# Blocks of the matmuls' moving operands at a pitch of 1360 bytes instead of 1344 in a decoder layer on one Trainium2 core

## The chip, the core and the metric

The kernel runs on one core of a Trainium2 chip. The metric is the device time of one execution, in microseconds. Before the change it is 1842.74 us (median of 3 runs, 1842.59 to 1842.75).

## What is computed

One layer of a hybrid decoder on 336 tokens (16 meta tokens, 256 of the prompt, 8 sequences of 8 new ones), model width 2048, all in fp32:

```python
xn = rmsnorm(x, g_mix)
z = xn @ w_in + b_in          # q, k, v, gates, o, u, c, b, ga, gb
h, m_state = mlstm_fn(q, k, v, ig, lf)                      # 4 heads of 256
h_a = jax.nn.sigmoid(zo) * h
conv_out, conv_state = conv_fn(zc * zu, w_conv)             # width 3
y_b = zb * conv_out
merged = jax.nn.sigmoid(zga) * (h_a @ p_a) + jax.nn.sigmoid(zgb) * (y_b @ p_b)
x = x + merged @ w_o
u = jax.nn.relu(rmsnorm(x, g_ffn) @ w_up)                   # width 8192
x = x + (u * u) @ w_down
```

and a last rmsnorm. Nearly all the work is in the products with `w_in`, `p_a`, `p_b`, `w_o`, `w_up` and `w_down`.

## The kernel before

**Products.** Activations are kept transposed: 128 features on the partitions, tokens along the free dimension. A tile such as `x_high` is `[128, 16, 336]`: sixteen blocks of 128 features, one behind the other in every partition, each of T = 336 fp32 values (1344 bytes). This distance from one block to the next is the pitch. Weights come from memory in units of 4 x 128 rows by 256 columns (512 KB) into a ring of four slots, `raw`. ScalarE rounds a unit to float32r (`w_high`, L645), VectorE computes what the rounding lost (`w_low`, L1003). The activations are split in the same way, `x_high` and `x_low`, `u_high` and `u_low` and so on. `blocks` then issues, for each of 2 column blocks b of the unit and each of 4 feature blocks k, three matmuls: high weights by high activations, high by low, low by high. The weights are the stationary operand, loaded ahead of each matmul; one block of the activations is the moving operand. A unit is 24 matmuls, a group of four units fills two PSUM banks.

**Stages.** The input and its split; the convolution branch (`convolution`, moving operand `x`, tokens 14 to 336: 322 columns); the gates' product (`gates`, 336 columns); four heads (336 columns for k and v, 320 for q, b and o; beside them small products for the attention and the states); the merge (`x`, `h_a`, `y_b`); `w_o` (`merged`); then four rounds of `w_up` (`x`) and `w_down` (`u`). Where tokens start at 16, a moving operand is `x[:, k, 16:336]`, 320 columns that start 64 bytes into the block. The operands `u`, `merged`, `h_a` and `y_b` hold 320 columns from the block's start, although their blocks too have room for 336. Products whose moving operand is none of these tiles are few: the sums of keys, the states, the rows that are broadcast over the partitions (`rows_split`), transposes.

**Where the tiles lie.** Every tile starts where the one before it ends, rounded up to 32 bytes. In the built program `x_high`, `x_low`, `u_high`, `u_low` and the other tiles of moving operands start 128 bytes past a multiple of 256, and so do `w_high` and `w_low`, whose 128-column pieces are 512 bytes apart, so that all weights start at the same place modulo 256. `rows_split` starts 96 bytes past a multiple of 256, which is 32 past a multiple of 64, and its second piece (columns 512 to 720) too.

**Waits.** An engine waits on semaphores: `unit_used` (TensorE has used a ring slot), `high_done`, `low_done` (the split is done), `evacuated` (a PSUM group is free).

Of the kernel before, what the change touches and what calls it, by code (L numbers as in the profile page):

```python
# [25 lines left out]
F32 = mybir.dt.float32  # L26
F32R = mybir.dt.float32r
ALU = mybir.AluOpType
ACT = mybir.ActivationFunctionType
P = 128  # L30
# [7 lines left out]
UK = 4  # L38
GC = 256
GB = GC // P  # L40


def build(nc, x_prompt, x_sample, state_C, state_n, state_m, state_conv, meta, g_mix, w_in, b_in,
# [7 lines left out]
    CW = w_conv.shape[2]  # L51
# [5 lines left out]
    T = TP + TS  # L57
    TO = T - T0
    KB = D // P
    assert DK == GC and DV == GC and H * DV == CW == H * GC and D % (P * UK) == 0  # L60
    assert T <= 512 and TP % P == NMETA and TS <= P and TAPS == 3
    MW = H * DV
# [57 lines left out]
    with ExitStack() as ctx:  # L120
# [3 lines left out]
        def tile(stack, name, shape, dt=F32):  # L124
            return stack.enter_context(nc.sbuf_tensor(name, shape, dt))
# [3 lines left out]
        wh = tile(ctx, "w_high", [P, RING, UK, GC], F32R)  # L129
        wl = tile(ctx, "w_low", [P, RING, UK, GC], F32R)  # L130
        xT = tile(ctx, "x_T", [P, KB, T])
        xh = tile(ctx, "x_high", [P, KB, T], F32R)
        xl = tile(ctx, "x_low", [P, KB, T], F32R)
        ident = tile(ctx, "ident", [P, P])
        ones = tile(ctx, "ones", [P, P])
        rbc = tile(ctx, "r_bc", [P, T])
# [1 line left out]
        vecT = tile(ctx, "vec_T", [P, 3 * KB + TAPS * CW // P])  # L138
        VG, VF, VL, VC = 0, KB, 2 * KB, 3 * KB
# [31 lines left out]
        with ExitStack() as st:  # L171
# [3 lines left out]
            gws = tile(st, "gate_w_split", [P, KB, P], F32R)  # L175
# [56 lines left out]
        heads.close()  # L232

        with ExitStack() as st:
            mgh = tile(st, "merged_high", [P, KB, T], F32R)
            hah = tile(st, "h_a_high", [P, MW // P, T], F32R)
            hal = tile(st, "h_a_low", [P, MW // P, T], F32R)
            ybh = tile(st, "y_b_high", [P, CW // P, T], F32R)
            ybl = tile(st, "y_b_low", [P, CW // P, T], F32R)
            with ExitStack() as early:  # L240
                clast = tile(early, "conv_last", [(TAPS - 1) * (1 + NB), CW])
            mgl = tile(st, "merged_low", [P, KB, T], F32R)
        sga, sgb = tmp[:, :, 0:TO], sqacc[:]
        hT = sqacc
        with ExitStack() as st:
            uh = tile(st, "u_high", [P, KB, T], F32R)
            ul = tile(st, "u_low", [P, KB, T], F32R)
            yo = tile(st, "y_out", [P, 3, D])
            ur = tile(st, "u_relu", [P, GB, TO])
            uq = tile(st, "u_squared", [P, GB, TO])  # L250
# [3 lines left out]
        M = [ps[:, 4 + n, :] for n in range(4)]  # L254
        HEAD_ACC = [0, 1, 0, 1, 2]
        XBANKS = [ps[:, 4:6, :], ps[:, 6:8, :]]
# [35 lines left out]
        s_xl = sem("x_low_ready")  # L292
# [329 lines left out]
        def _(act):  # L622
            a = nc.scalar
# [42 lines left out]
            def x_high(k0, k1):  # L666

                for k in range(k0, k1):
                    act.wait_ge(s_xtr, k // 2 + 1)
                    a.activation(xh[:, k, :], XBANKS[k // 2 % 2][:, k % 2, 0:T], ACT.Copy,  # L670
                                 scale=vecT[:, VG + k:VG + k + 1]).then_inc(s_xh, 1)

            def first_split(half):
# [96 lines left out]
            with act.Fori(0, H) as h:  # L770
# [13 lines left out]
                for p in range(UH):  # L784
# [10 lines left out]
                    if p == 5:  # L795
                        act.wait_ge(s_x, h + 1)
                        for n, ((k0, nk), (q0, nq, off)) in enumerate(zip(KT, QT)):
                            ins = a.activation(E[0:nk, off:off + nq], E[0:nk, off:off + nq], ACT.Exp, scale=-1.0,
                                               bias=acol[0:nk, n, ds(h, 1)])
# [7 lines left out]
                    if p == 9:  # L807
# [7 lines left out]
                        for n in range(2):  # L815
                            ins = a.activation(kst[:, n, :], M[1][0:SK, DK * n:DK * n + DK], ACT.Copy,
                                               scale=wklow[:, n, ds(h, 1)])
# [89 lines left out]
            with act.Fori(0, NMG // 2) as jj:  # L907
                for pair in range(2):
# [7 lines left out]
                    for b in range(GB):  # L916
                        ins = a.activation(xh[:, ds(GB * j + b, 1), T0:T], xT[:, ds(GB * j + b, 1), T0:T], ACT.Copy,
                                           scale=vecT[:, ds(VF + GB * j + b, 1)])
# [69 lines left out]
        def _(dve):  # L988
            v = nc.vector
# [28 lines left out]
            def x_low(k0, k1):  # L1018

                for k in range(k0, k1):  # L1020
                    dve.wait_ge(s_xh, k + 1)
                    v.scalar_tensor_tensor(xl[:, k, :], XBANKS[k // 2 % 2][:, k % 2, 0:T], vecT[:, VG + k:VG + k + 1],
                                           xh[:, k, :].bitcast(F32), ALU.mult, ALU.subtract).then_inc(s_xl, 1)

            def x_plain(quarter):

# [225 lines left out]
            with dve.Fori(0, H) as h:  # L1252
# [8 lines left out]
                for p in range(UH):  # L1261
# [4 lines left out]
                    if p == 4:  # L1266
# [3 lines left out]
                        for n, ((k0, nk), (q0, nq, off)) in enumerate(zip(KT, QT)):  # L1270
                            m = mask[0:nk, q0 - k0:q0 - k0 + nq] if n < 2 else tmask[:]
                            ins = v.scalar_tensor_tensor(E[0:nk, off:off + nq], bc[0:nk, q0:q0 + nq],
                                                         acol[0:nk, n, ds(h, 1)], m, ALU.max, ALU.add)
# [19 lines left out]
                    if p == 9:  # L1293
# [5 lines left out]
                        for n in range(2):  # L1299
                            ins = v.scalar_tensor_tensor(kst[:, n, :], M[1][0:SK, DK * n:DK * n + DK],  # L1300
                                                         wkcol[0:SK, 2 + n, ds(h, 1)], kst[:, n, :].bitcast(F32),
                                                         ALU.mult, ALU.subtract)
# [236 lines left out]
        def _(pe):  # L1539
            def product(out, lhsT, rhs, start=True, stop=True):  # L1540
                return pe.matmul(out, lhsT, rhs, start=start, stop=stop)  # L1541
# [48 lines left out]
            def gates():  # L1590

                pe.wait_ge(s_ghl, 4)
                for k in range(KB):
                    product(M[3][:, 0:T], gws[:, k, :], xh[:, k, :], start=k == 0, stop=False)
                    ins = product(M[3][:, 0:T], gws[:, k, :], xl[:, k, :], start=False, stop=k == KB - 1)
                ins.then_inc(s_gp, 1)

            def blocks(s, acc, rh, rl, kb, c0, first, last, ks=range(UK), bs=range(GB)):
# [101 lines left out]
            with pe.Fori(0, H) as h:  # L1700
                for p in range(UH):
# [48 lines left out]
                    if p == 18:  # L1750
# [5 lines left out]
                        for e in range(GB):  # L1756
# [7 lines left out]
                            for n in (1, 2):  # L1764
                                (k0, nk), (q0, nq, off) = KT[n], QT[n]
                                pe.matmul(out[:, q0 - T0:q0 - T0 + nq], vt[0:nk, n - 1, c], E[0:nk, off:off + nq],  # L1766
                                          start=False, stop=False, skip_group_check=True)
# [187 lines left out]
```

## Time and profile before

| | |
|---|---|
| Median of 3 runs | 1842.74 us |
| The profiled execution's own time: its span from first to last instruction | 1840.9 us |
| TensorE (PE) busy | 1830.1 us |
| VectorE busy | 948.7 us |
| ScalarE busy | 708.3 us |
| Granted TensorE clock, mean | 0.999 |

The span is 1.8 us below the median of the runs, which is the time around the instructions. Matmuls are pipelined: the profile gives each a duration from its first read to its last write, and the next one starts long before it ends. What a matmul costs in a dense stream is the distance between two starts. "Idle before" counts only stretches in which no matmul was in flight.

### The profile page before, as it was taken

The numbers are of one execution on the slowest core, as the hardware profiler recorded it, in microseconds if no ns is written. First come the engines' busy times: TensorE is split into PE (matmuls) and PEld (weight loads), VectorE is DVE, ScalarE is ACT, GpSimd is POOL, SyncE is SP. The second block draws the span as 40 slices with busy tenths as digits, with TensorE's granted clock in tenths as the row PEclk, the third lists the DMA queues.
The fourth block names the chain that finished last, engine by engine and source line by source line (L and its number), as shares of the span: only waits on it lengthen the run. The fifth ranks groups of instructions, "written<-read, shape, count | busy, mean of one in ns | idle before, by whom it ended". The sixth has DMA issues, their size and how long they took to land.

```text
span 1840.9 us, 33605 instructions
## 1 busy us (share of the span) xinstructions
PE 1830.1 (99%) x12561; PEld 1826.5 (99%) x12561; DVE 948.7 (52%) x1078; ACT 708.3 (38%) x863; POOL 40.9 (2%) x87
## 2 busy tenths in 40 slices
PE   9999999999999999999999999999999999999998
PEld 8999999999999999999999999999999999999998
DVE  6665656565644444445565544454445544455543
ACT  6444454545433333333433333333223333333433
POOL 2001000000100000000000000000000000000000
PEclk9999999999999999999999999999999999999999
DMA  8555667685654554544454444444444544444442
GB/s 230 149 137 184 190 194 218 190 229 172 189 151 145 152 150 146 150 156 150 137 159 150 148 148 150 151 145 159 149 148 138 158 150 151 148 154 149 137 158 93
DMA packets 293652, 292.86 MB, mean 159 GB/s; under 512 B 10742, under 2 KB 291222, under 8 KB 293608
## 3 DMA queue, kind: packets, MB, share of 16 engines
q1 hardware_dynamic: 282260, 282.12, 50.6%
q10 hardware_dynamic: 11044, 9.81, 1.6%
q8 instruction: 29, 0.48, 0.1%
q0 software_dynamic: 304, 0.34, 0.1%
q14 instruction: 15, 0.12, 0.0%
HBM read 280.05 MB, written 12.17 MB: 159 GB/s over the span
## 4 chain that ended last, share of the span: by engine, by line
PE 99%; DMA 0%; SPq 0%; issue 0%; ACT 0%
PE ps L1541 97%; DMA x_tok<-in_x_prompt_dram 0%; PE ps L1879 0%; PE ps L1563 0%; PE ps L1696 0%; PE ps L1697 0%; PE ps L1766 0%; PE ps L1768 0%; SPq L414 0%; PE ps L1759 0%; SPq L416 0%; PE ps L1760 0%; PE ps L1762 0%; PE ps L1814 0%; PE ps L1747 0%
## 5 line engine op out<-in xcount | busy, mean ns | idle before, releaser
L1003 DVE TENSOR_TENSOR w_low<-raw,w_high 128x1024 fp32r<-128x1024 f32 x511 | 619.2, 1224 | 589.4 <-ACT w_high L645 586.3
L645 ACT ACTIVATE w_high<-raw 128x1024 fp32r<-128x1024 f32 x511 | 533.0, 1056 | 670.5 <-PE ps L1541 663.6
L1541 PE MATMUL ps<-x_low,w_high 128*128 128x320 f32 (+2 forms) x2432 | 753.9, 310 | 0.0
L1541 PE MATMUL ps<-x_high,w_low 128*128 128x320 f32 (+2 forms) x2432 | 751.5, 309 | 0.0
L1541 PE MATMUL ps<-x_high,w_high 128*128 128x320 f32 (+2 forms) x2432 | 750.9, 309 | 0.2 <-ACT w_high L677 0.2
L1541 PEld LDWEIGHTS ps<-x_high,w_high 128*128 128x128 f32 x2432 | 456.7, 188 | 1.0 <-issue 0.6
L1541 PEld LDWEIGHTS ps<-x_high,w_low 128*128 128x128 f32 x2432 | 457.5, 188 | 0.0
L1541 PEld LDWEIGHTS ps<-x_low,w_high 128*128 128x128 f32 x2432 | 456.5, 188 | 0.1
L1541 PE MATMUL ps<-u_low,w_high 128*128 128x320 f32 x1024 | 317.2, 310 | 0.0
L1541 PE MATMUL ps<-u_high,w_low 128*128 128x320 f32 x1024 | 315.8, 308 | 0.0
L1541 PE MATMUL ps<-u_high,w_high 128*128 128x320 f32 x1024 | 314.1, 307 | 0.0
L1541 PEld LDWEIGHTS ps<-u_high,w_low 128*128 128x128 f32 x1024 | 193.0, 189 | 0.0
L1541 PEld LDWEIGHTS ps<-u_high,w_high 128*128 128x128 f32 x1024 | 192.4, 188 | 0.0
L1541 PEld LDWEIGHTS ps<-u_low,w_high 128*128 128x128 f32 x1024 | 192.1, 188 | 0.0
L1541 PE MATMUL ps<-merged_low,w_high 128*128 128x320 f32 x256 | 79.3, 310 | 0.0
L1541 PE MATMUL ps<-merged_high,w_low 128*128 128x320 f32 x256 | 78.9, 308 | 0.0
L1541 PE MATMUL ps<-merged_high,w_high 128*128 128x320 f32 x256 | 78.5, 307 | 0.0
L935 ACT ACTIVATE u_high<-u_squared 128x640 f32 (+1 forms) x32 | 23.7, 740 | 140.2 <-DVE u_squared L1467 140.2
L1541 PEld LDWEIGHTS ps<-merged_high,w_low 128*128 128x128 f32 x256 | 48.3, 189 | 0.0
L1541 PEld LDWEIGHTS ps<-merged_high,w_high 128*128 128x128 f32 x256 | 48.1, 188 | 0.0
L1541 PEld LDWEIGHTS ps<-merged_low,w_high 128*128 128x128 f32 x256 | 48.0, 188 | 0.0
L1504 DVE TENSOR_TENSOR x_T<-ps,x_T 128x640 f32 (+1 forms) x31 | 25.6, 825 | 42.1 <-PE ps L1541 42.1
(317 smaller groups left out, 1151.7 us busy)
## 6 DMA issues: line engine op xcount, KB each, us to landing
raw<-in_w_in_dram SPq DMA_DIRECT2D x175, 512.0 KB, 3.8
raw<-in_w_up_dram SPq DMA_DIRECT2D x128, 512.0 KB, 3.9
raw<-in_w_down_dram SPq DMA_DIRECT2D x128, 512.0 KB, 3.4
raw<-in_w_o_dram SPq DMA_DIRECT2D x32, 512.0 KB, 3.5
C_state<-in_state_mlstm_C_dram SPq DMA_DIRECT2D x16, 512.0 KB, 6.7
raw<-in_state_mlstm_C_dram SPq DMA_DIRECT2D x16, 512.0 KB, 4.0
out_dram<-C_state ACTq DMA_DIRECT2D x8, 1024.0 KB, 7.6
raw<-in_p_a_dram SPq DMA_DIRECT2D x16, 512.0 KB, 4.3
```

Source lines behind the costliest of these rows:

```text
L645: a.activation(wh[:, s % RING], raw[:, s % RING], ACT.Copy).then_inc(high_done, 1)
L935: a.activation(uh[:, ds(GB * j, GB), 0:TO], uq[:], ACT.Copy).then_inc(s_uh, 1)
L1003: v.tensor_tensor(wl[:, s % RING], raw[:, s % RING], wh[:, s % RING].bitcast(F32), ALU.subtract).then_inc(low_done, 1)
L1504: v.tensor_tensor(x2, ACC[pair][:, :, 0:TO], x2, ALU.add).then_inc(evacuated, 1)
L1541: return pe.matmul(out, lhsT, rhs, start=start, stop=stop)
```

## The change

All blocks of the tiles that serve as moving operands get room for 340 values instead of 336, four of which are never touched. The pitch is 1360 bytes. The slices that had taken a whole block are now written `0:T`. Blocks that started at multiples of 64 bytes (at 0, 64, 128 and 192 modulo 256 in turn) now start at sixteen different multiples of 16 modulo 256 in turn. The starts of the tiles themselves move by multiples of 128 bytes.

```diff
+PITCH = 340
...
-        xh = tile(ctx, "x_high", [P, KB, T], F32R)
-        xl = tile(ctx, "x_low", [P, KB, T], F32R)
+        xh = tile(ctx, "x_high", [P, KB, PITCH], F32R)
+        xl = tile(ctx, "x_low", [P, KB, PITCH], F32R)
...
-            mgh = tile(st, "merged_high", [P, KB, T], F32R)
-            hah = tile(st, "h_a_high", [P, MW // P, T], F32R)
-            hal = tile(st, "h_a_low", [P, MW // P, T], F32R)
-            ybh = tile(st, "y_b_high", [P, CW // P, T], F32R)
-            ybl = tile(st, "y_b_low", [P, CW // P, T], F32R)
+            mgh = tile(st, "merged_high", [P, KB, PITCH], F32R)
+            hah = tile(st, "h_a_high", [P, MW // P, PITCH], F32R)
+            hal = tile(st, "h_a_low", [P, MW // P, PITCH], F32R)
+            ybh = tile(st, "y_b_high", [P, CW // P, PITCH], F32R)
+            ybl = tile(st, "y_b_low", [P, CW // P, PITCH], F32R)
...
-            mgl = tile(st, "merged_low", [P, KB, T], F32R)
+            mgl = tile(st, "merged_low", [P, KB, PITCH], F32R)
...
-            uh = tile(st, "u_high", [P, KB, T], F32R)
-            ul = tile(st, "u_low", [P, KB, T], F32R)
+            uh = tile(st, "u_high", [P, KB, PITCH], F32R)
+            ul = tile(st, "u_low", [P, KB, PITCH], F32R)
...
-                    product(M[3][:, 0:T], gws[:, k, :], xh[:, k, :], start=k == 0, stop=False)
-                    ins = product(M[3][:, 0:T], gws[:, k, :], xl[:, k, :], start=False, stop=k == KB - 1)
+                    product(M[3][:, 0:T], gws[:, k, :], xh[:, k, 0:T], start=k == 0, stop=False)
+                    ins = product(M[3][:, 0:T], gws[:, k, :], xl[:, k, 0:T], start=False, stop=k == KB - 1)
```

TensorE's instructions, their order and their sizes are the same in both. The only instructions that the change adds are an address computation or two in the loop after `w_o`, where `x_high` and `x_low` are written anew: two on ScalarE, and on VectorE those seen here (each twice in the program's text). VectorE, in the first half of that loop, before:

```order
L1427 TENSOR_TENSOR x_T<-ps,x_T 128x2x320
L1428 REGISTER_ALU
L1430 TENSOR_TENSOR sq_acc<-sq_acc,tmp 128x640
L1433 ISA
L1433 SCALAR_TENSOR_TENSOR x_low<-x_T,vec_T,x_high 128x320
L1433 ISA x2
L1433 SCALAR_TENSOR_TENSOR x_low<-x_T,vec_T,x_high 128x320
```

The same place now:

```order
L1428 TENSOR_TENSOR x_T<-ps,x_T 128x2x320
L1429 REGISTER_ALU
L1431 TENSOR_TENSOR sq_acc<-sq_acc,tmp 128x640
L1434 ISA x2
L1434 SCALAR_TENSOR_TENSOR x_low<-x_T,vec_T,x_high 128x320
L1434 ISA x2
L1434 REGISTER_ALU
L1434 SCALAR_TENSOR_TENSOR x_low<-x_T,vec_T,x_high 128x320
```

One ISA and one REGISTER_ALU came in, since 680 values per pair of blocks take one step more to compute than 672; nothing moved.

## Rows read from the trace of the kernel before

**Rows 1.** The page: span, parts 1, 2 and 4 (the chain that ended last).

```profile
span 1840.9 us, 33605 instructions
PE 1830.1 (99%) x12561; PEld 1826.5 (99%) x12561; DVE 948.7 (52%) x1078; ACT 708.3 (38%) x863; POOL 40.9 (2%) x87
PEclk9999999999999999999999999999999999999999
PE 99%; DMA 0%; SPq 0%; issue 0%; ACT 0%
```

**Rows 2.** Waits of the whole span: who waited for whom, total, times, longest.

```profile
ACT w_high L645 <- PE ps L1541: 663.6, 296, 5.6
DVE w_low L1003 <- ACT w_high L645: 586.3, 336, 2.9
...
PE ps L1549 <- POOL ident L539: 1.6, 1, 1.6
PE ps L1563 <- DMA x_tok<-in_x_prompt_dram: 1.2, 1, 1.2
...
PE ps L1541 <- ACT w_high L677: 0.2, 1, 0.2
```

**Rows 3.** Page part 5, the product line by operands: count, busy us, mean ns.

```profile
L1541 PE MATMUL ps<-x_low,w_high 128*128 128x320 f32 (+2 forms) x2432 | 753.9, 310 | 0.0
...
L1541 PE MATMUL ps<-u_low,w_high 128*128 128x320 f32 x1024 | 317.2, 310 | 0.0
L1541 PE MATMUL ps<-u_high,w_low 128*128 128x320 f32 x1024 | 315.8, 308 | 0.0
L1541 PE MATMUL ps<-u_high,w_high 128*128 128x320 f32 x1024 | 314.1, 307 | 0.0
...
L1541 PE MATMUL ps<-merged_low,w_high 128*128 128x320 f32 x256 | 79.3, 310 | 0.0
```

**Rows 4.** Timeline of a w_down stage: start, duration in us; starts 12 matmuls apart.

```profile
1099.76 0.31 PE L1541 MATMUL ps<-u_high,w_high 128*128 128x320 f32 x1
...
1101.52 0.31 PE L1541 MATMUL ps<-u_high,w_high 128*128 128x320 f32 x1
...
1103.27 0.31 PE L1541 MATMUL ps<-u_high,w_high 128*128 128x320 f32 x1
```

**Rows 5.** Tile u_high: durations in ns, min/median/max.

```profile
L1541 PE MATMUL ps<-u_high,w_high x1024: 303/307/312, 1041.0 to 1826.1; 128*128 128x320 f32 x171
L1541 PE MATMUL ps<-u_high,w_low x1024: 305/308/309, 1041.3 to 1826.4; 128*128 128x320 f32 x171
```

**Rows 6.** Groups by form, TensorE: other widths and other moving operands.

```profile
L1541 PE MATMUL ps<-x_high,w_high 128*128 128x336 f32 x256 | 81.3, 318 | 0.0
L1541 PE MATMUL ps<-x_high,w_low 128*128 128x336 f32 x256 | 81.2, 317 | 0.0
L1541 PE MATMUL ps<-x_low,w_high 128*128 128x336 f32 x256 | 81.0, 316 | 0.0
L1541 PE MATMUL ps<-x_low,w_high 128*128 128x322 f32 x256 | 78.6, 311 | 0.0
L1541 PE MATMUL ps<-q_T,k_T 128*128 128x256 f32 x16 | 4.1, 380 | 0.0
L1541 PE MATMUL ps<-q_T,k_T 128*128 128x144 f32 x16 | 2.6, 286 | 0.0
L1541 PE MATMUL ps<-rows_split,chosen_head 128*128 128x512 f32 x4 | 1.6, 392 | 0.0
L1541 PE MATMUL ps<-rows_split,chosen_head 128*128 128x208 f32 x4 | 1.0, 258 | 0.0
```

**Rows 7.** Writers of the moved tiles on ScalarE and VectorE, tile u_high.

```profile
L935 ACT ACTIVATE u_high<-u_squared x32: 738/740/742, 944.8 to 1716.4; 128x640 f32 x30, 128x640 fp32r<-128x640 f32 x2
L1469 DVE TENSOR_TENSOR u_low<-u_squared,u_high x32: 824/826/828, 945.6 to 1717.3; 128x640 f32 x30, 128x640 fp32r<-128x640 f32 x2
```

More of the change, by code:

```diff
@@ L669, in x_high @@
                     act.wait_ge(s_xtr, k // 2 + 1)
-                    a.activation(xh[:, k, :], XBANKS[k // 2 % 2][:, k % 2, 0:T], ACT.Copy,
+                    a.activation(xh[:, k, 0:T], XBANKS[k // 2 % 2][:, k % 2, 0:T], ACT.Copy,
                                  scale=vecT[:, VG + k:VG + k + 1]).then_inc(s_xh, 1)
@@ L1021, in x_low @@
                     dve.wait_ge(s_xh, k + 1)
-                    v.scalar_tensor_tensor(xl[:, k, :], XBANKS[k // 2 % 2][:, k % 2, 0:T], vecT[:, VG + k:VG + k + 1],
-                                           xh[:, k, :].bitcast(F32), ALU.mult, ALU.subtract).then_inc(s_xl, 1)
+                    v.scalar_tensor_tensor(xl[:, k, 0:T], XBANKS[k // 2 % 2][:, k % 2, 0:T], vecT[:, VG + k:VG + k + 1],
+                                           xh[:, k, 0:T].bitcast(F32), ALU.mult, ALU.subtract).then_inc(s_xl, 1)
             def x_plain(quarter):
```

## The prediction

> **What bounds the kernel now.** I read the page first. TensorE is busy for 1830.1 of the 1840.9 us, and it is 99% of the chain that ended last [rows 1]. The granted clock stays in its top step (2.4 GHz) in all forty slices [rows 1]. Next the waits: ScalarE waited 663.6 us for TensorE to give back ring slots, VectorE 586.3 us for ScalarE, but the waits on TensorE's own side are of 1.6 us and less, all in the first stages [rows 2]. So weights, splits and evacuations are early everywhere, and the time is the sum of the distances between the starts of matmuls. The reader should see that no other engine has a say, and that an edit can only matter through what one matmul takes.
>
> What does one take? In a w_down stage matmuls of 320 columns start 12 apart at 1099.76, 1101.52 and 1103.27 [rows 4]: 3.51 us for 24, or 146.2 ns each. The mean durations of the same form are 307, 308 and 310 ns [rows 3], 308.3 on average, so a duration is the distance to the next start and some 162 ns of pipeline. That makes the durations a ruler with which short groups can be read too.
>
> At 2.4 GHz, the clock of [rows 1], 320 columns at one per cycle are 133.3 ns. 146.2 is 12.9 ns more. Is that a fixed cost of a matmul, or one per column? Other widths tell [rows 6]. The fp32 products of `q_T` and `k_T` take 380 ns with 256 columns and 286 with 144: 94 / 112 = 0.839 ns a column, half of the clock's rate (0.833) and hardly anything else. The float32r products of `rows_split` take 392 with 512 and 258 with 208: 134 / 304 = 0.441 ns a column, where the clock would give 0.417. So at full rate a column costs 6% more than a cycle, and at half rate, where the reads have time to spare, it does not. The cost grows with what is read, and [rows 5] show one thing more: with the same operation, width and clock, `u_high` by `w_high` takes from 303 to 312 ns. The likeliest source of both is how the moving operand comes out of the on-chip memory, and the start address of a block is the one thing that differs between blocks. This is what the change touches.
>
> **The change part by part.** *Matmuls.* Those that read a moved tile: three products for each of 2432 (x), 1024 (u), 256 (merged), 128 (h_a) and 128 (y_b) blocks, with the gates' 32 in all 3 x 3968 + 32 = 11,936 (the first three counts are in [rows 3], the others from the loops over 8 column groups, 2 units of 4 blocks and 2 column blocks). One nanosecond on each is 11.9 us, 0.65% of the time; nothing hides it, since TensorE waits for nothing.
>
> Bounds from both sides: if all took the 303 ns of the shortest (u_high by w_high), against the mean of 308.3, the kernel would gain 5.3 x 11.936 = 63 us; if all took 312, lose 3.7 x 11.936 = 44 us [rows 5]. These are ends for single blocks. Since the change goes through sixteen start places in turn, the mean over them must lie far inside.
>
> For the mean, the nearest rows with other start places are two. *First*, `rows_split` starts 32 bytes past a multiple of 64, where all 320-column blocks now start at multiples of 64. Its line through 208 and 512 columns passes 320 columns at 258 + 112 x 0.441 = 307.4 ns, where the moved tiles have 308.3: 0.9 ns less [rows 3, 6]. *Second*, the 322-column products start 56 bytes into a block, so 56 past a multiple of 64. The clean row has 311 ns [rows 6]; the same slope from 308.3 gives 308.3 + 2 x 0.441 = 309.2. That is 1.8 ns more. But the 336-column products start at multiples of 64 and stand at 317 on average against 308.3 + 16 x 0.441 = 315.4, which is 1.6 more as well [rows 6]; a start off the multiples of 64 is therefore not what makes the second case dear, and 56 is off the multiples of 16 too, where no 320- or 336-column block of the changed kernel lies.
>
> So I take the first row: twelve of the sixteen new starts are no multiples of 64, and I give them 0.9 ns less, the other four stay. 0.75 x 0.9 x 11.936 = 8.1 us less. It rests on eight matmuls of two widths with other weights, and I know it to be weak.
>
> The Trainium skill, "SBUF — State Buffer", section Specifications, gives cachelines of 16 bytes and says that each crossing to a new line pays a penalty. Both pitches are multiples of 16 (84 and 85 lines), a 320-column read covers 80 lines in either kernel, and by that rule alone the sum would be 0.0 us and the time 1842.7. The trace agrees with a cost that grows with the bytes read, and disagrees with the rule as the whole story: 303 and 312 ns are for reads of the same number of lines. That is why I don't take it.
>
> *Writers.* ScalarE and VectorE write `u_high` and `u_low` two blocks at a time in 740 and 826 ns [rows 7]; over the new gap the count of elements is the same. I put it at nothing. If it were 10% more, 32 writes of each would take some 5 us more, under the 663.6 and 586.3 us for which these engines stand idle [rows 2]. Only with that cover gone would a late `u_high` stop w_down.
>
> *Address computations.* Two instructions more per pass on ScalarE and VectorE in a loop of four passes: register work of a few tenths of a us in total, under the same idle time. Nothing.
>
> *Feeding a faster TensorE.* VectorE, the busiest behind it, has 948.7 us of work [rows 1]; it does not limit at any gain considered here.
>
> **The sum.** 1840.9 - 8.1 = 1832.8 us of span; the runs' median lies 1.8 us above the profiled span, so 1834.6 us, 0.44% less.
>
> **The rivals.** A measurement of this kernel can tell about 0.2% (3.7 us) from no change; the three runs agree within 0.01%.
>
> 1. *Forecast, cheaper starts*: 1834.6 us, own range 1822 to 1839. For it: the 0.9 ns of the one full-rate stream that starts at 32 modulo 64. Against: the rounding of two groups is of the same order as the difference. Chance 0.40.
> 2. *Nothing to be told*: 1842.7, within 3.7. The dear and cheap starts are there in both kernels and average out: with the four starts of today the mean is near the middle of 303 and 312 [rows 5], and sixteen may have the same. The rule of 16-byte lines, in the page cited above, would end here too. Chance 0.22.
> 3. *Slower: reads off the multiples of a wider unit cost more.* A 320-column read (1280 bytes) fills whole units of 32 or 64 bytes when it starts at a multiple of 64, and touches one more when it doesn't. The place is every product that reads a moved block; the price, by the 322-column row, is 1.8 ns [rows 6]. Twelve starts of sixteen: 0.75 x 1.8 x 11.936 = 16 us, so 1859; with all sixteen 21 us, 1864. Against: the 336-column row, dear without that. It decides where the mean of a 320-column form rises above 308.6, since 0.3 ns are the 3.7 us. Chance 0.31.
> 4. *A rhythm of its own*: cheap (303 to 304 ns) and dear durations follow one another in a fixed order in the trace, so a matmul's cost may depend on what stands around it. Another order of starts could then lock into cheap ones only, at half the lower bound 30 us less, 1812, or into dear ones, 22 us more, 1865. Chance 0.07, 0.04 of it below.
>
> **How the numbers follow.** Faster by over 0.2%: 0.40 + 0.04 = 0.44. Within 0.2%: 0.22. Slower: 0.31 + 0.03 = 0.34. Signs are nearly open, so the range has to take in both: from 1812 (half the lower bound) to 1864 (all starts at the second row's price), which leaves out under 2 in 10.
>
> **What the profile after would show.** If I am right, the 320-column rows read 307 to 308 on average where they had 308.3, the 12-apart starts are under 1.75 us, the spread between min and max of `u_high` by `w_high` is as wide as now or wider with more durations in it, and rows that read no moved tile (`rows_split`, `q_T`) are where they were. If rival 3 is right, the same rows read 309 to 310. If rival 2, 308.3, with the order of durations changed. Wrong in the mechanism would be: means unchanged to 0.1 ns and the same order of durations (the start address has no say), or a TensorE that waits. Wrong in size: that a start at 16 or 48 modulo 64, which no row here shows, is not like one at 32.

## The result and the profile after

The changed kernel takes 1848.99 us (median of 6 runs, 1848.83 to 1849.18); the kernel before, timed beside it, takes 1842.67 (6 runs, 1842.56 to 1842.91). The ratio is 1.0034, 95% interval 1.0024 to 1.0044: slower by 6.3 us, where 8.1 us less had been forecast.

The page after (span, parts 1, 2 and 4) answers to [rows 1]:

```profile
span 1847.2 us, 33629 instructions
PE 1836.3 (99%) x12561; PEld 1832.7 (99%) x12561; DVE 948.5 (51%) x1078; ACT 708.6 (38%) x863; POOL 40.8 (2%) x87
PEclk9999999999999999999999999999999999999999
PE 99%; DMA 0%; SPq 0%; issue 0%; ACT 0%
```

TensorE is busy 6.2 us longer with the same 12,561 matmuls at the same granted clock, and the span is 6.3 us longer. The other engines have the work they had. The waits after answer to [rows 2]:

```profile
ACT w_high L646 <- PE ps L1542: 668.6, 296, 5.6
DVE w_low L1004 <- ACT w_high L646: 589.3, 337, 2.9
...
PE ps L1564 <- DMA x_tok<-in_x_prompt_dram: 1.0, 1, 1.0
```

ScalarE waits 5.0 us longer for ring slots, and TensorE still waits for nobody. So the whole difference lies in the distance from one matmul to the next. Page part 5 and the groups by form, after, answer to [rows 3] and [rows 6] (busy us, mean ns of one):

```profile
L1542 PE MATMUL ps<-u_low,w_high 128*128 128x320 f32 x1024 | 316.6, 309 | 0.0
L1542 PE MATMUL ps<-u_high,w_low 128*128 128x320 f32 x1024 | 316.2, 309 | 0.0
L1542 PE MATMUL ps<-u_high,w_high 128*128 128x320 f32 x1024 | 315.8, 308 | 0.0
...
L1542 PE MATMUL ps<-x_high,w_high 128*128 128x336 f32 x256 | 81.2, 317 | 0.0
L1542 PE MATMUL ps<-rows_split,chosen_head 128*128 128x512 f32 x4 | 1.6, 392 | 0.0
L1542 PE MATMUL ps<-rows_split,chosen_head 128*128 128x208 f32 x4 | 1.0, 258 | 0.0
```

The mean duration of `u`'s products rose by 0.5 ns (948.6 us over 3072 against 947.1 [rows 3]). Products that read no moved tile stayed. The tile `u_high` after answers to [rows 5] and [rows 7] (min/median/max in ns):

```profile
L1542 PE MATMUL ps<-u_high,w_high x1024: 304/308/314, 1043.6 to 1832.4; 128*128 128x320 f32 x171
L1542 PE MATMUL ps<-u_high,w_low x1024: 302/309/314, 1043.9 to 1832.7; 128*128 128x320 f32 x171
L936 ACT ACTIVATE u_high<-u_squared x32: 738/740/742, 947.2 to 1722.1; 128x640 f32 x30, 128x640 fp32r<-128x640 f32 x2
```

The spread is wider and the writer is what it was.

Durations proved too blunt a ruler. From here on I measure with starts: two rows of one stage, 672 matmuls (28 units) apart. With a start printed to 0.01 us, such a pair is good to some 0.02 ns. The first w_down stage before:

```profile
1045.26 0.31 PE L1541 MATMUL ps<-u_high,w_low 128*128 128x320 f32 x1
...
1143.45 0.31 PE L1541 MATMUL ps<-u_high,w_low 128*128 128x320 f32 x1
```

and after:

```profile
1045.21 0.31 PE L1542 MATMUL ps<-u_high,w_low 128*128 128x320 f32 x1
...
1143.86 0.31 PE L1542 MATMUL ps<-u_high,w_low 128*128 128x320 f32 x1
```

98.19 / 672 = 146.12 ns before, 98.65 / 672 = 146.80 after: 0.7 ns more, where the durations rose by 0.5. Means over all stages of each kind, by all starts of the trace, pauses left out:

| moving operand | matmuls | before, ns | after, ns | us in all |
|---|---|---|---|---|
| `x`, 320 columns | 5760 | 146.27 | 146.89 | +3.6 |
| `u` | 3072 | 146.11 | 146.81 | +2.2 |
| `merged` | 768 | 146.11 | 146.81 | +0.5 |
| `h_a`, `y_b` | 768 | 146.16 | 146.92 | +0.6 |
| 336 columns | 768 | 154.45 | 153.93 | -0.4 |
| 322 columns | 768 | 148.47 | 148.70 | +0.2 |

The sum is 6.7 us; 6.3 were measured.

### The profile page after: what moved, and what is told of

Same layout as the page of the kernel before. It is cut to its first block, busy times and chain, and to the rows that moved or that the text cites. A ratio compares the mean times of both kernels' runs of the same rounds, so it can differ in the third digit from the quotient of the medians.

```text
span 1847.2 us, 33629 instructions
## 1 busy us (share of the span) xinstructions
PE 1836.3 (99%) x12561; PEld 1832.7 (99%) x12561; DVE 948.5 (51%) x1078; ACT 708.6 (38%) x863; POOL 40.8 (2%) x87
## 4 chain that ended last, share of the span: by engine, by line
PE 99%; DMA 0%; SPq 0%; issue 0%; ACT 0%
PE ps L1542 97%; DMA x_tok<-in_x_prompt_dram 0%; PE ps L1880 0%; PE ps L1564 0%; PE ps L1697 0%; PE ps L1698 0%; PE ps L1767 0%; PE ps L1769 0%; SPq L415 0%; PE ps L1760 0%; SPq L417 0%; PE ps L1763 0%; PE ps L1761 0%; PE ps L1748 0%; PE ps L1815 0%
```

## The experiments

My first theory after the result (A in the texts ahead of each run) was that a start place has a price of its own, with the sign of the forecast turned. Its rivals: what counts is where weights and blocks lie relative to each other (B); and the order in which the starts follow one another (C, near rival 4). In all kernels with `LAY` each moved tile is a view into a somewhat larger tile, so that the first block can lie anywhere; `LAY` gives the pitch and the offset in values of 4 bytes, for some kernels also an extra distance between high and low tile:

```diff
+        def blocks_of(stack, name, n):
+            pitch, off = LAY[name.rsplit("_", 1)[0]]
+            t = tile(stack, name, [P, n * pitch + (64 if off else 0)], F32R)
+            return t[:, off:off + n * pitch].rearrange("p (k t) -> p k t", t=pitch)
```

Times of kernels without an interval are single runs, beside a run or more of the kernel before on the same chip. "ns" is always the distance between starts of 320-column matmuls. `x`, `u` and `merged` have long stages of 768 matmuls; `h_a` and `y_b` have only eight short ones of 48 each, so their values carry more of what stands next to them.

**Shift single tiles, or step otherwise.**

```diff
+LAY = {"x": (336, 0), "u": (336, 4), "merged": (336, 8), "h_a": (336, 12), "y_b": (336, 16)}
```

> Pitch 1344 as before, but inside their tiles the blocks start 16 bytes later for u, 32 later for merged, 48 later for h_a and 64 later for y_b; x as before. Distance between matmul starts with 320 columns is 146.1 ns in the kernel before and 146.8 in the changed one. Theory A (a start off the multiples of 64 bytes costs, 0.7 ns over 12 of 16 starts, so 0.9 ns each): u, merged and h_a go to 147.0, y_b stays at 146.1; the time is 4 us above before. Theory B (what counts is where a block starts modulo 256 relative to where the weights start): u, merged, h_a change, in sizes and signs that differ; y_b, whose four starts are the same four in another turn, stays. Theory C (only the step from one block to the next counts, since it sets the order in which the starts follow): nothing changes, time 1842.7.

1852.38 us (before: 1843.31). `u`, 16 bytes further, stepping by 1344 as ever:

```profile
1045.31 0.32 PE L1547 MATMUL ps<-u_high,w_low 128*128 128x320 f32 x1
...
1145.18 0.32 PE L1547 MATMUL ps<-u_high,w_low 128*128 128x320 f32 x1
```

99.87 / 672 = 148.62 ns, against 146.12. `merged` (32 further) has 146.7, `h_a` (48) 145.7, `y_b` (64) 146.5. So a pure offset matters, by more than the whole change. A (147.0 for the first three) and C (nothing changes) both miss.

```diff
+LAY = {"x": (336, 0), "u": (352, 0), "merged": (320, 0), "h_a": (320, 0), "y_b": (320, 16)}
```

> All starts at multiples of 64 bytes, with other steps between blocks: u 1408 bytes (two starts in turn, 128 and 0 modulo 256), merged and h_a 1280 (always 128), y_b 1280 from 64 bytes in (always 192); x as before. Theory A: every 320-column form stays at 146.1 ns, time 1842.7. Theories B and C: they differ from 146.1 and from each other; if the short distances of the kernel before (142 ns for some blocks at 128 and 192) belong to the start place, merged, h_a and y_b fall to 143 to 145; u stays near 146.

1843.69 us (before: 1843.31). The mean of `u` is 146.39, of the others 146.6 to 146.7; neither the 146.1 of A nor the 143 to 145 guessed for B and C came. The mean of `u` hides something, to which I come below.

```diff
+LAY = {"x": (336, 0), "u": (324, 0), "merged": (328, 0), "h_a": (332, 0), "y_b": (344, 0)}
```

> Other pitches that are multiples of 16 bytes: u 1296, merged 1312, h_a 1328, y_b 1376 (sixteen, eight, sixteen and eight different starts modulo 256); x as before. Theory A: u and h_a 146.8 ns (12 of 16 starts off the multiples of 64), merged and y_b 146.6 (half of the starts). Theory B: u and h_a go through the same sixteen starts as the changed kernel in another order, so 146.8 if only the start counts. Theory C: four different values, no rule from how many starts are off 64.

1845.7 us (before: 1843.31). `u` (1296 bytes) 146.5, `merged` (1312) 147.1, `h_a` (1328) 146.3, `y_b` (1376) 146.5. Layouts that go through many starts lie near one another, a little above the four starts of before. The 146.8 that A and B gave for `u` and `h_a` did not come.

**Shift the weights, alone or with the blocks.**

```diff
+        SHIFT, WIDE = 4, RING * UK * GC
+        whf = tile(ctx, "w_high", [P, WIDE + 64], F32R)
+        wlf = tile(ctx, "w_low", [P, WIDE + 64], F32R)
+        wh, wl = (t[:, SHIFT:SHIFT + WIDE].rearrange("p (r k c) -> p r k c", r=RING, k=UK) for t in (whf, wlf))
```

> Pitch 1344 and all moving blocks at multiples of 64 as before, but all weights (the stationary operand) start 16 bytes later: 144 modulo 256 instead of 128. Theory A: no change, 146.1 ns, 1842.7 us. Theory B (relative place): every 320-column form moves away from 146.1 as u does in the run with u 16 bytes later, with the sign of a shift by minus 16; x, u, merged, h_a and y_b all alike. Theory C: no change.

1847.98 us (before: 1843.31), though no moving block has moved. `u` stands at 146.7 in all four w_down stages:

```profile
1045.21 0.31 PE L1549 MATMUL ps<-u_high,w_high 128*128 128x320 f32 x1
...
1143.79 0.31 PE L1549 MATMUL ps<-u_high,w_high 128*128 128x320 f32 x1
```

98.58 / 672 = 146.70 ns.

Next, both 16 bytes further:

```diff
+LAY = {"x": (336, 4), "u": (336, 4), "merged": (336, 4), "h_a": (336, 4), "y_b": (336, 4)}
+        SHIFT, WIDE = 4, RING * UK * GC
```

> Pitch 1344, all moving blocks and all weights start 16 bytes later together. In the runs so far 16 bytes on u alone gave 148.6 ns between starts instead of 146.1, and 16 bytes on the weights alone 146.7. Theory B (a matmul's read of its moving block gets in the way of the weight load beside it, so only their relative place counts): the distances are those of the kernel before, 146.1 ns, and the time is that of before. Theory D (each stream has a cost of its own for where it starts, counted from a fixed point of the memory): costs near those of the single shifts, 146.7 to 149, and a time 6 to 30 us above before.

1842.67 us against 1842.67, ratio 1.000 (0.999 to 1.001), `u` at 146.11. By itself the one shift gives +2.5 ns on `u`, the other +0.6; together they give nothing. A price per start place of a block cannot do that: with `u`'s blocks 16 bytes further, 148.6 ns became 146.1 when the weights (and the blocks of the other tiles) moved as well. How fast the blocks stream depends on where the weights lie too. The +0.6 alone would be weak evidence, since one and the same layout can show a step of that size (below); the 2.5 ns are more than any such step here.

**Load less.** `HALF` is 64: most matmuls load 64 weight columns instead of 128. Half of the output features are thereby left out of those sums; the moving stream is the same, but only half as many sums are written to PSUM.

```diff
+                        product(acc[0:HALF, b, :], hi[:, 0:HALF], ml, start=False, stop=False)
```

> Nearly all matmuls of the weight products load 64 weight columns instead of 128 (only half of the output features is computed in these); moving operands and layout as before, pitch 1344. Theory B: the weight load is half as long, so half of the 10 ns above the clock's 135 to 136 ns goes, 141 ns between starts, the time 60 us below before. Theory D: the excess belongs to the moving read alone, 146.1 ns stays, 1842.7 us.

1825.69 us (before: 1842.67), `u` at 144.7 in place of 146.1, in the window from 1044 to 1148 us:

```profile
1044.00:1148.00 104.00, 104.00 (x721) 96.65 (x720) 43.07 (x38) 31.81 (x30) 0.00 (x0) 1.00 0.46 151
```

The count behind the first PE number is that of matmuls; the next is of weight loads, which now leave gaps (96.65 of 104.00 us). (A window also counts the matmuls in flight at its edges; with their 0.31 us it holds some 104.3 us of starts, and 104.3 / 721 = 144.7.) Neither the 141 nor the 146.1 of the two theories came. Fewer loaded columns, faster moving stream. It is no clean proof that the two reads contend: the writes to PSUM were halved too, and 144.7 is hardly below the 145.0 that a layout with full loads reaches further down. The runs with shifted weights are the stronger sign. The Trainium skill, "TensorE: Matmul & The Clock Gate", Part 2, says that TensorE has two independent read ports and that loading the next weights takes no bandwidth from the running matmul. The float32r stream here does not fit that: with `u`'s blocks 16 bytes further in both, it runs at 148.6 ns with the weights in their old place and at 146.1 with the weights 16 bytes further. Whether bandwidth is what the load takes, no run shows.

**Everything 48 bytes further.**

```diff
+LAY = {"x": (336, 12), "u": (336, 12), "merged": (336, 12), "h_a": (336, 12), "y_b": (336, 12)}
```

> Pitch 1344, all moving blocks 48 bytes into their tiles, weights as before. h_a alone at 48 gave 145.7 ns against 146.1 to 146.2. If the cost is one of places alone, all 320-column forms fall to 145.7 and the time by 0.4 x 11,936 = 5 us, to 1838. Theory A (starts off 64 cost) would give 10 us more. If h_a's value came from its short runs between other tiles, u and x may go either way.

1830.98 us against 1842.67, ratio 0.9937 (0.9920 to 0.9953). It beats both kernels. `u` in the first w_down stage, then the longest waits:

```profile
1045.26 0.31 PE L1547 MATMUL ps<-u_high,w_high 128*128 128x320 f32 x1
...
1142.70 0.31 PE L1547 MATMUL ps<-u_high,w_high 128*128 128x320 f32 x1
```

```profile
ACT w_high L651 <- PE ps L1547: 654.3, 295, 5.6
DVE w_low L1009 <- ACT w_high L651: 573.8, 332, 2.9
```

97.44 / 672 = 145.00 ns, and once a stage has settled the same in `x`, `u` and `merged` (145.00 to 145.04 over the long stages without an interruption), and the engines behind have idle time to spare.

**Off the multiples of 16.**

```diff
+LAY = {"x": (336, 0), "u": (336, 2), "merged": (336, 1), "h_a": (336, 6), "y_b": (336, 24)}
```

> Pitch 1344; blocks start 8 bytes into the tile for u, 4 for merged, 24 for h_a, 96 for y_b; x as before. If lines of 16 bytes are what is read, u, merged and h_a cover 81 lines instead of 80 and take 1/80 more, 147.9 ns, y_b covers 80 and starts at 32 modulo 64. If only places count, no rule from the lines: values between 145.7 and 148.6 as in the runs so far.

1859.79 us (before: 1842.67). `u`, 8 bytes further:

```profile
1047.43 0.31 PE L1547 MATMUL ps<-u_low,w_high 128*128 128x320 f32 x1
...
1148.23 0.31 PE L1547 MATMUL ps<-u_low,w_high 128*128 128x320 f32 x1
```

100.80 / 672 = 150.00 ns; `merged` (4 bytes) 149.6, `h_a` (24) 148.4, `y_b` (96) 146.5. The first two are the dearest of all; the 148.4 lies below the 148.6 of `u` at 16 bytes. The 16-byte lines of the Trainium skill, "SBUF — State Buffer", Specifications, point the same way (81 lines instead of 80). But 1/80 of 146.1 would be 1.8 ns, not 3.9, and at the same count of lines the runs range from 145.0 to 148.6.

**How far does a place matter?** The low tiles 256 bytes further from the high ones:

```diff
+LAY = {"x": (336, 0, 64), "u": (336, 0, 64), "merged": (336, 0, 64), "h_a": (336, 0, 64), "y_b": (336, 0, 64)}
```

> Pitch 1344 and blocks at multiples of 64 as before, but in every pair the low tile lies 256 bytes further from the high one (distance 256 modulo 512 instead of 0). The changed kernel had this too, as a side effect of its larger tiles. Theory B with a period of 256 bytes: nothing changes, 146.1 ns and 1842.7. Theory B with a period of 512 or more: the 320-column distances move by some tenths of a ns, the time by 2 to 10 us, either sign.

1842.67 us against 1842.49, ratio 1.0001 (0.9991 to 1.0010), and `u` and `merged` at 146.11 as before. Then 48 bytes again, with high and low tile in one piece:

```diff
+LAY = {"x": (336, 12, 0), "u": (336, 12, 0), "merged": (336, 12, 0), "h_a": (336, 12, 0), "y_b": (336, 12, 0)}
```

> All moving blocks 48 bytes later as in the run that gave 1831.0, but with the high and low tiles at their old distance (0 modulo 512; that run had 256). If 48 bytes do it alone: 144.7 ns and 1831 again. If the distance had a part in it: another value, back towards 146.

1831.12 us against 1842.49, 0.9937 (0.9920 to 0.9953), 145.00 ns: the 48 bytes do it alone. The 1360 pitch in `u` and `merged` only, with an extra 256 bytes between `u_high` and `u_low`, and `merged` 48 bytes further:

```diff
+LAY = {"x": (336, 0, 0), "u": (340, 0, 64), "merged": (340, 12, 0), "h_a": (336, 0, 0), "y_b": (336, 0, 0)}
```

> Two variants of the pitch 1360, in two tiles. u: low tile 256 bytes further, so that its distance is 0 modulo 512 as at pitch 1344. If the loss of the changed kernel came from the distance, u falls from 146.8 to 146.1 ns; if from the starts, it stays at 146.8. merged: all blocks 48 bytes later. With sixteen starts the set of starts is the same one, turned, so 146.8 stays if only the set counts. x, h_a, y_b as before: 146.1 to 146.3.

1846.85 us (before: 1842.49), 146.80 and 146.97 ns. So the loss of `u` in the changed kernel comes from the starts of its blocks and not from the distance between high and low tile, and at this pitch 48 bytes of offset bring nothing. `w_low` 256 bytes further, by an unused tile ahead of it and one behind (`ctx` is the stack of tiles):

```diff
+        tile(ctx, "gap_a", [P, 64])
+        tile(ctx, "gap_b", [P, 64])
```

> Layout of before, but w_low lies 256 bytes further from w_high (256 modulo 512 instead of 0). Period 256: no change, 146.1 ns, 1842.7. Period 512 or more: all 320-column forms move together, perhaps to the 146.7 of the run with the weights 16 bytes later, which had this distance too.

1842.54 us (before: 1842.49), 146.11. In what was tried, 256 bytes further is the same place.

**Is it the relative place?** If so, weights at 16 with blocks at 64 (48 apart) should be as cheap as weights at 0 with blocks at 48:

```diff
+LAY = {"x": (336, 16, 0), "u": (336, 16, 0), "merged": (336, 16, 0), "h_a": (336, 16, 0), "y_b": (336, 16, 0)}
+        SHIFT, WIDE = 4, RING * UK * GC
```

> Pitch 1344; weights 16 bytes later and all moving blocks 64 bytes later, so the blocks lie 48 bytes further from the weights than before. If only the relative place modulo 256 counts, this is the run with blocks 48 bytes later again: 145.0 ns, 1831. If it is the multiples of 64 under the moving blocks that count together with unaligned weights, it is the run with the weights 16 bytes later: 146.7 ns, 1848.

1848.91 us (before: 1842.70): the 1831 did not come. One start only, repeated for all blocks, at 16, 32 and 48 bytes, and the 1360 pitch plus 256 in `u`:

```diff
+LAY = {"x": (336, 0, 0), "u": (404, 0, 0), "merged": (320, 4, 0), "h_a": (320, 8, 0), "y_b": (320, 12, 0)}
```

> u: pitch 1616 = 1360 + 256, so the same sixteen starts modulo 256 in the same order as in the changed kernel, at other distances: 146.8 ns if only starts modulo 256 count. merged, h_a, y_b: pitch 1280, so every block has one and the same start, 16, 32 and 48 bytes past the weights' place (with 0 this gave 146.7). If a class modulo 64 has its own cost, whatever the order: 148.6, 146.7 and 145.0 as at pitch 1344. If the order of the starts makes the cost: other values. x as before, 146.3.

1846.24 us (before: 1842.70). `merged`, whose blocks all start 16 bytes further:

```profile
817.99 0.31 PE L1552 MATMUL ps<-merged_low,w_high 128*128 128x320 f32 x1
...
915.65 0.31 PE L1552 MATMUL ps<-merged_low,w_high 128*128 128x320 f32 x1
```

97.66 / 672 = 145.33 ns; `h_a` and `y_b` have 146.6, `u` (1616 bytes) 146.80 like 1360. None of the three single starts has the value of its class. The last three w_up stages, their layout untouched, went from 146.1 to 146.7, of which more below.

Weights at 64, blocks at 48:

```diff
+LAY = {"x": (336, 12, 0), "u": (336, 12, 0), "merged": (336, 12, 0), "h_a": (336, 12, 0), "y_b": (336, 12, 0)}
+        SHIFT, WIDE = 16, RING * UK * GC
```

> Pitch 1344; weights 64 bytes later, moving blocks 48 bytes later: the blocks are 16 bytes nearer than before, as in the run with the weights 16 bytes later, but it is the moving blocks that are off the multiples of 64, as in the run with blocks 48 bytes later. Only the relative place modulo 64 counts, not which of four starts comes first: 145.0 ns, 1831. Only the relative place modulo 256 counts, and which start comes first too: 146.7 and 1848.

1830.27 us (before: 1842.70), 145.0 ns: as cheap as weights at 0 with blocks at 48.

Weights at 48 alone, blocks where they were:

```diff
+        SHIFT, WIDE = 12, RING * UK * GC
```

> Pitch 1344; weights 48 bytes later, moving blocks as before: relative place minus 48, the class of 16 bytes modulo 64. By class: 148.6 ns as u had with 16 bytes, time 1842.7 + 2.5 x 11,936 ns = 1872. If unaligned weights have another pattern: some other value.

1846.07 us (before: 1842.70), `u` 146.39, where 148.6 ns and 1872 us stood for the rule by class. The two that test the relative place, first with 16 and 64, then with 64 and 48, in the window of the first w_down stage:

```profile
1044.00:1148.00 104.00, 104.00 (x711) 104.00 (x710) 43.81 (x40) 32.48 (x31) 0.00 (x0) 1.00 0.47 149
```

```profile
1044.00:1148.00 104.00, 104.00 (x719) 104.00 (x719) 42.73 (x39) 31.86 (x30) 0.00 (x0) 1.00 0.49 153
```

711 matmuls against 719 in 104.3 us of starts: 146.7 and 145.0 ns. With both at 16 and 64, and with the weights at 0 and the blocks at 48, the blocks lie 48 bytes past the weights, and the values are 146.7 and 145.0; so the relative place alone does not decide either. What changed nothing was a shift by 64 bytes at pitch 1344, which only turns the cycle of four starts: of the blocks (with the weights at 16, 146.7 both times) or of the weights (with the blocks at 48, 145.0 both times). A single start at 16 is cheap and a single start at 48 is not; with steps of 64 between blocks it is the other way round (148.6 and 145.0). What stands beside a start in the sequence seems to count, and the next runs ask for that.

**Only the order.** All tiles at 48 bytes and 1344, but `u` at 1472, which visits the same four starts in the opposite order (steps of 192 modulo 256 instead of 64), and `merged` at 1328:

```diff
+LAY = {"x": (336, 12, 0), "u": (368, 12, 0), "merged": (332, 12, 0), "h_a": (336, 12, 0), "y_b": (336, 12, 0)}
```

> x, h_a and y_b as in the run with all blocks 48 bytes later at pitch 1344 (145.0 ns). u: 48 bytes later with pitch 1472, so the same four starts modulo 256 in the opposite order. merged: 48 bytes later with pitch 1328, eight or more starts. If the set of starts makes the cost, u stays at 145.0; if the order does, u moves by some tenths to 2 ns, either sign. merged has no rule and should lie with the many-start layouts, 146 to 147.

1834.67 us (before: 1844.22); `u` 145.56, `merged` 146.93. The same cycle backwards, 0.56 ns more in all four stages. Then `u` at 1408 (steps of 128 modulo 256, so two of the starts), and `merged` at 1344 with 112 bytes, the same cycle entered one block later:

```diff
+LAY = {"x": (336, 12, 0), "u": (352, 12, 0), "merged": (336, 28, 0), "h_a": (336, 12, 0), "y_b": (336, 12, 0)}
```

> x, h_a and y_b as in the run with all blocks 48 bytes later. u: 48 bytes later with pitch 1408, two of the four starts in turn. merged: pitch 1344, 112 bytes later, the same cycle of four starts entered one block later: 145.0 if it is the cycle that counts. u: between 144 and 147, with no rule from the single starts (the one fixed start of 48 gave 146.6).

1837.99 us (before: 1844.22); `u` 147.22, `merged` 145.01. The block at which the cycle is entered has no price. That the order has one is likely, not shown: 0.56 ns is also the step between two values of one layout, as follows.

**One layout, two rhythms.** The last piece needs no run of its own: here are two w_up stages of the kernel before, with the same tiles, the same weights' places and the same order, and windows of 100 us:

```profile
938.00:1038.00 100.00, 100.00 (x684) 100.00 (x683) 54.72 (x55) 34.00 (x36) 0.00 (x0) 1.00 0.49 152
1158.00:1258.00 100.00, 100.00 (x686) 100.00 (x685) 52.21 (x50) 33.29 (x36) 0.00 (x0) 1.00 0.47 146
```

684 matmuls against 686. By all starts, the first stage runs at 146.67 ns here and the three others at 146.11. But not all of it: its first 48 matmuls repeat those of the later stages, distance by distance, to within 1 ns (1750, 1758 and 1753 ns for the first three dozens, both times). Then, in the first stage alone, two products for the sum of squares (`sq_acc` by `ones`) come in between, and one of the next starts is 0.39 us late:

```profile
934.75 0.31 PE L1541 MATMUL ps<-x_high,w_low 128*128 128x320 f32 x1
934.89 0.70 PE L1541 MATMUL ps<-sq_acc,ones 128*128 128x320 f32 x2
935.19 0.55 PE L1541 MATMUL ps<-x_high,w_high 128*128 128x320 f32 x1
935.58 0.31 PE L1541 MATMUL ps<-x_low,w_high 128*128 128x320 f32 x1
```

Behind them every 12 take 1760 ns, to the end of the stage; the later stages, without this break, stay at 1753. The start up to the break is the same, so it is the break that moved the rhythm of one and the same layout. With all blocks 48 bytes further there is the same break and 1740 on both sides of it, so not every layout is moved.

Another stage ahead can do it too: with `x` and the weights untouched, the second to fourth w_up stages run at 146.11 in the kernel before and at 146.65 or 146.66 in four kernels where `u` was laid out otherwise (16 bytes further; 1296; 1360; 1616 bytes). In the kernel with 8 bytes on `u`, the four w_up stages alternate, 146.67, 146.11, 146.66, 146.11. And `u` at 1408 bytes without an offset (the second kernel of the experiments), in its first and second w_down stage:

```profile
1044.00:1144.00 100.00, 100.00 (x689) 100.00 (x688) 42.05 (x37) 31.74 (x31) 0.00 (x0) 1.00 0.47 149
1270.00:1370.00 100.00, 100.00 (x684) 100.00 (x683) 41.76 (x37) 29.78 (x29) 0.00 (x0) 1.00 0.48 152
```

145.56 ns and then 146.67. With four starts the distances, or their sums over 12 matmuls, recur (with `u` at 16 bytes only every 24), and in most stages the sum over 12 is one of 1740 ns (145.00), 1746.7 (145.56), 1753.3 (146.11) and 1760 (146.67). They lie 6.7 ns apart, as much as 16 periods of 2.4 GHz (6.67 ns). The stream falls into a repeating pattern within some 36 matmuls, and which one depends on the layout and on what the stream did just before. Why these sums and no others is not shown. With the 1360 pitch the starts recur only every 16 blocks, and all long stages without an interruption stand between 146.80 and 146.82.

## Why the prediction was wrong

1. **What bounds the kernel**: right. TensorE's own waits stay at 1.6 us and less, and 0.6 to 0.8 ns more on average for the 320-column matmuls of every moved tile are the result.
2. **The count and the price of a nanosecond**, 11,936 matmuls and 11.9 us: right. The weighted mean of the table's differences, 0.56 ns, gives the 6.7 us.
3. **A cost of reading, proportional to the bytes, that depends on the start**: half right. Blocks' starts do change the time (145.0 to 150.0 ns), but so does the place of the weights (148.6 against 146.1 ns with the same blocks). I had looked only at the moving operand, although the page shows weight loads busy for 99% of the span beside the matmuls [rows 1]. That the cost of reading is proportional to the bytes, no run tested.
4. **"twelve of the sixteen new starts are no multiples of 64, and I give them 0.9 ns less"**: this is the step that failed. It took a start for a thing with a price, read off one stream of eight matmuls [rows 6], and multiplied by a count of starts. Tested directly, starts at 32 modulo 64 (`merged`, pitch 1344) ran at 146.7 ns, 0.6 more than before instead of 0.9 less; starts at 16 gave 148.6 and at 48 145.0. And these are no prices either: `u`'s blocks at 16 fell from 148.6 to 146.1 when the weights moved along, and one layout holds 146.11 and 146.67 in one trace. There is no price per start to sum. The 8.1 us less became 6.3 more.
5. **The ruler**: too blunt for the question. Durations rose 0.5 ns where distances rose 0.7, and the argument turned on 0.9 ns between two rounded durations. The trace of the kernel before already held the better one, and with it the two rhythms of w_up: 684 against 686 matmuls in 100 us.
6. **Writers, address computations, feeding**: right, nothing.
7. **Rival 2**, nothing: 6.3 us are beyond the 3.7. **Rival 3** had the sign, and by durations its threshold of 308.6 was met (308.8), but its mechanism falls: it made every start off the multiples of 64 dear, and the cheapest layout found has none on them. Its 1859 us were 10 too many. **Rival 4**, a rhythm of its own, is the mechanism nearest to what the runs show; I gave it 0.07. Its sizes, 1812 and 1865, came from minima and maxima of durations, and no layout came near the lower one (the best 1830.3).
8. **The range**, 1812 to 1864, holds the 1849.0, but only because it took in both signs; that is its width and no insight.

Shown: the pitch of 1360 bytes makes the distances longer through the starts of the blocks (`u` alone at 1360 stands at 146.80 too); the places of blocks and of weights each change the distance, 256 bytes more change nothing, and the stream runs in repeating patterns, of which one layout can hold two. Likely, but not shown apart from these patterns: a price of the order. Open: what in the chip makes the patterns, why they cost the changed kernel 0.7 ns, and a rule that gives a layout's value beforehand. I found none. Since a layout can hold more than one rhythm, I can't exclude that the kernel with 16 and 64 could also run at 145.0 if entered otherwise. Why `x` at 320 columns is a little dearer elsewhere (5760 at 146.89 on average, 146.82 in the last three w_up stages) wasn't looked into, nor was 1360 tried for all tiles with another offset.

## What to carry to other kernels

In this kernel, where TensorE runs float32r without waiting, the place of the operands was worth up to 0.7% less time (1830.3 us) and 0.9% more (1859.8), and no price per address foretold it. Where another kernel is bound in the same way, try a few offsets of the moving tiles (here 16, 32 and 48 bytes at the same pitch), and take the one that gives the same low distance in all stages; offsets of 4 and 8 bytes were the dearest here. Measure with starts some hundred matmuls apart, stage by stage; durations and means over stages hide what happens. And when a forecast rests on multiplying a tiny difference by thousands of instructions, first ask the trace whether the same instruction with the same operands costs the same in two stages.

## What the runs showed of the hardware

- In layouts with four starts, sums of distances over 12 matmuls (24 with `u` at 16 bytes) settle within some 36 matmuls and then stay the same while ScalarE, VectorE and the DMA queues do varying work: 1740 ns (145.00) in all nine long stages of the kernel with 48 bytes. What these engines read and write does not seem to touch TensorE's reads.
- The place of the weights matters to the moving stream (148.6 against 146.1 ns on `u` with its blocks 16 bytes further). With 64 loaded columns instead of 128, and half the sums written, it is 1.4 ns faster.
- Two other products and one late start (0.39 us) moved one and the same layout from 1753 to 1760 ns per 12 matmuls for the rest of the stage.
- A shift by 48 bytes, no instruction changed in kind or number, gives 0.63% (1830.98 against 1842.67 us).
